# Second block's attention: softmax normalised after the values product instead of before the transposes

## The edit

The exponentials are transposed as they are. The reciprocals of a pair's two sums are spread by TensorE over 64 partitions each (the column broadcast as weights, the identity as the moving matrix) into columns 128 to 255 of the bank of the pair before, VectorE copies that to `sp`, and it multiplies the values product by it in place of the copy to `HH`. The mask is added to the scores by a second matmul of the identity and the mask into PSUM. The sink takes no column any more: it bounds the maximum, and ScalarE makes its exponential of one column, which VectorE adds to the sums. ScalarE alternates exponentials and copies of transposes. The values of pair `i-2` and the spread for pair `i-1` are made in one step.

```diff
             def pe_scores(self, pe, u):
...
-                mms(pe, b[:, 0:n], [(lq, lk)]).then_inc(st.pe("scores", u), 1)
+                t = pe.matmul(b[:, 0:n], lq, lk, start=True, stop=not (h < 4 and q < 2))
+                if h < 4 and q < 2:
+                    m0 = 128 * (1 - q)
+                    t = pe.matmul(b[:, m0:m0 + 128], ident, con_(f"win{q}"), start=False, stop=True)
+                t.then_inc(st.pe("scores", u), 1)
...
             def pe_turn(self, pe, u):
...
-                st.wait_ge(pe, "p", u)
+                st.wait_ge(pe, "exp", u)
...
             def pe_values(self, pe, u):
                 st = self.st
+                o = bank_of(pe, st, self.ro, "o", u)
+                if u >= 0:
+                    t = self.pe_pair(pe, u, o)
+                if u + 2 < len(self.units):
+                    st.wait_ge(pe, "rd", u + 2)
+                    for r in range(2):
+                        t = pe.matmul(o[64 * r:64 * r + 64, 128:256], self.col("rd", u + 2 + r).broadcast_to([P, 64]), ident, start=True, stop=True)
+                t.then_inc(st.pe("o", u), 1)
...
-                    for u in self.pair(i):
-                        self.act_rest(act, u)
-                    for u in self.pair(i):
-                        self.act_exp(act, u)
-                    for u in self.pair(i - 1):
...
+                    for r in range(2):
+                        for u in self.pair(i)[r:r + 1]:
+                            self.act_exp(act, u)
+                        for u in self.pair(i - 1)[r:r + 1]:
+                            self.act_turned(act, u)
...
             def act_exp(self, act, u):
...
+                act.activation(self.pr[u % 4][:, 0:n], bank[self.ro.of["s", u][0]][:, 0:n], ACT.Exp, bias=nm, accum_out=self.col("den", u)).then_inc(st.act("exp", u), 1)
+                st.at["evicted", ("s", u)] = st.at["exp", u]
                 if h < 4:
...
+                    act.activation(self.col("sink", u), par_(f"sink{self.l}", h), ACT.Exp, bias=nm).then_inc(st.act("sink", u), 1)
...
             def dve(self, dve):
...
+                    for u in self.pair(i - 1)[0:1]:
+                        self.dve_inverse(dve, u)
                     for ev in self.between[i][0:1]:
                         self.dve_late(dve, ev)
-                    if i >= 2:
...
-                        st.wait_ge(dve, "o", u)
-                        dve.tensor_copy(HH[:, c, 128 * q:128 * q + 128], bank[self.ro.of["o", u][0]][:, 0:128]).then_inc(st.dve("evicted", ("o", u)), 1)
-                    for u in self.pair(i):
...
-                        dve.reciprocal(rd, den).then_inc(st.dve("rd", u), 1)
-                        st.wait_ge(dve, "rd", u)
-                        dve.tensor_scalar(p[:, 0:n], p[:, 0:n], rd, None, MUL).then_inc(st.dve("p", u), 1)
+                    if i >= 1:
+                        self.dve_scaled(dve, 2 * i - 4)
...
             def dve_most(self, dve, u):
...
                 if h < 4:
-                    s = self.sc[self.kept(u)]
...
-                    if q < 2:
-                        m0, z0 = 128 * (1 - q), 128 * q
-                        dve.tensor_tensor(s[:, m0:m0 + 128], b[:, m0:m0 + 128], con_(f"win{q}"), ADD)
-                        dve.tensor_copy(s[:, z0:z0 + 128], b[:, z0:z0 + 128]).then_inc(st.dve("masked", u), 1)
-                    else:
-                        dve.tensor_copy(s[:, 0:n], b[:, 0:n]).then_inc(st.dve("evicted", ("s", u)), 1)
-                    dve.tensor_copy(s[:, n:n + 1], par_(f"sink{self.l}", h)).then_inc(st.dve("sink", u), 1)
...
-                    dve.tensor_reduce(nm, s[:, 0:n + 1], AX.X, MAX, negate=True).then_inc(st.dve("most", u), 1)
+                    most = self.col("most", u)
+                    dve.tensor_reduce(most, b[:, 0:n], AX.X, MAX, negate=True).then_inc(st.dve("most of keys", u), 1)
...
+                    dve.tensor_scalar(nm, most, self.no_sinks[:, h:h + 1], None, MIN).then_inc(st.dve("most", u), 1)
...
+            def dve_scaled(self, dve, u):
+                st = self.st
+                o = bank[self.ro.of["o", u][0]]
+                st.wait_ge(dve, "o", u)
+                if u >= 0:
+                    q, c, _ = self.units[u]
+                    st.wait_ge(dve, "spread", u)
+                    dve.tensor_tensor(HH[:, c, 128 * q:128 * q + 128], o[:, 0:128], self.sp[u // 2 % 2], MUL).then_inc(st.dve("evicted", ("o", u)), 1)
+                if u + 2 < len(self.units):
+                    st.wait_ge(dve, "shared keys")
+                    dve.tensor_copy(self.sp[u // 2 % 2 - 1], o[:, 128:256]).then_inc(st.dve("spread", u + 2), 1)
+                    st.at["evicted", ("o", u)] = st.at["spread", u + 2]
+
+            def dve_inverse(self, dve, u):
+                st = self.st
+                den = self.col("den", u, 2)
+                if self.heads(u)[1] < 4:
...
+                    dve.tensor_tensor(den, den, self.col("sink", u, 2), ADD).then_inc(st.dve("whole", u), 1)
...
+                dve.reciprocal(self.col("rd", u, 2), den).then_inc(st.dve("rd", u), 1)
```

More of the change, by code:

```diff
@@ L1866, in __init__ @@
                 self.buf2 = [work[:, WORK - CW * (i + 1):WORK - CW * i] for i in range(3)]
-                self.sc = [work[:, WORK - CW + 516 * i:WORK - CW + 516 * i + 516] for i in range(2)]
                 wk, at = area(scratch)
-                self.pr = [wk(516) for _ in range(4)]
+                self.pr = [wk(512) for _ in range(4)]
+                self.sp = [self.kr[:, 128 * i:128 * i + 128] for i in range(2)]
                 self.pT = [work[:, WORK - 3 * CW + 512 * i:WORK - 3 * CW + 512 * i + 512] for i in range(4)]
                 assert at[0] <= WORK - 3 * CW
-                self.s4 = [small[:, 16 + 4 * i:20 + 4 * i] for i in range(5)]
+                self.cols = [k8(small[:, 16 + 10 * i:26 + 10 * i], 2) for i in range(3)]
+                self.no_sinks = small[:, 46:50]
                 ro = self.ro = Rota(list(range(8)))
@@ L1941, in __init__ @@
                                 put(1, (3, 4), "t", u)
-                        if j == 2 and i >= 2:
+                        if j == 2 and i >= 1:
                             put(2, (5,) if both else (5, 6), "o", 2 * i - 4)
@@ L2170, in pe_values, with pe_pair @@
                 st = self.st
+                o = bank_of(pe, st, self.ro, "o", u)
[6 more added lines that the diff above has]
+                t.then_inc(st.pe("o", u), 1)
+            def pe_pair(self, pe, u, o):
+                st = self.st
                 _, h, n, k0 = self.heads(u)
-                o = bank_of(pe, st, self.ro, "o", u)
                 if h < 4:
@@ L2190, in pe_values @@
                                       start=j == 0, stop=j == n // P - 1)
-                t.then_inc(st.pe("o", u), 1)
+                return t
             def act_part(self, act, name, part):
@@ L2279, in act_late, with act_turned @@
                     act.activation(self.vC[:, h, :], bank[self.ro.of["uv", h][0]][:, :], ACT.Copy).then_inc(st.act("evicted", ("uv", h)), 1)
[L2281 to L2286, removed]
+            def act_turned(self, act, u):
+                st, n = self.st, self.heads(u)[2]
+                st.wait_ge(act, "turned", u)
+                if u >= 4:
+                    st.wait_ge(act, "o", u // 2 * 2 - 4)
+                act.activation(self.pT[u % 4][:, 0:n], bank[self.ro.of["t", u][0]][:, 0:n], ACT.Copy).then_inc(st.act("evicted", ("t", u)), 1)
             def act_exp(self, act, u):
@@ L2290, in act_exp @@
                 q, h, n, k0 = self.heads(u)
-                s4, p = self.s4[u % 5], self.pr[u % 4]
-                nm, den = s4[:, 0:1], s4[:, 1:2]
+                nm = self.col("less", u)
                 st.wait_ge(act, "most", u)
@@ L2295, in act_exp, with col @@
                     st.wait_ge(act, "turned", u - 4)
+                act.activation(self.pr[u % 4][:, 0:n], bank[self.ro.of["s", u][0]][:, 0:n], ACT.Exp, bias=nm, accum_out=self.col("den", u)).then_inc(st.act("exp", u), 1)
+                st.at["evicted", ("s", u)] = st.at["exp", u]
                 if h < 4:
-                    s = self.sc[self.kept(u)]
-                    act.activation(p[:, 0:n + 1], s[:, 0:n + 1], ACT.Exp, bias=nm, accum_out=den).then_inc(st.act("exp", u), 1)
-                else:
[L2300 to L2308, removed]
+                    act.activation(self.col("sink", u), par_(f"sink{self.l}", h), ACT.Exp, bias=nm).then_inc(st.act("sink", u), 1)
+            def col(self, name, u, n=1):
+                i = ("most", "less", "den", "sink", "rd").index(name)
+                return self.cols[u // 2 % 3][:, i, u % 2:u % 2 + n]
             def scratch_free(self, eng):
@@ L2394, in dve @@
                 dve.tensor_scalar(small[:, 0:1], par_(f"qn{l}"), 0.125, None, MUL).then_inc(st.dve("gq"), 1)
+                dve.tensor_scalar(self.no_sinks, par_(f"sink{l}", 0, 4), -1.0, None, MUL).then_inc(st.dve("no sinks"), 1)
                 for ev in self.events:
@@ L2408, in dve @@
```

(46 more changed lines are left out.)

## The program it belongs to

```python
# A: window attention with a sink, 4 heads of 64; keys are 256 tokens and 256 context tokens
s_loc = jnp.where(valid, s_loc, NEG_INF)          # |k - q| <= 128
p = softmax(concatenate([s_loc, s_ctx, sink_logit], -1))
out = p[..., :n_loc] @ vb + p[..., n_loc:n_loc + n_ctx] @ v_ctx
# context queries of A: softmax over [context keys, sink]
# B: p = softmax(q k^T / 8); out = p v          4 heads of 64
# C: p = softmax((q_nope k_nope + q_rope k_rope) * 96 ** -0.5); out = p v    8 heads of 96, values of 64
y = concatenate([y_a, y_b, y_c], -1) @ w_out
```

## The kernel as it stood

| | us |
|---|---|
| median of 3 executions | 1886.42 |
| lowest to highest | 1884.93 to 1895.74 |
| span of the profiled execution | 1879.1 |
| PE busy in the span | 1715.1 (91%) |
| DVE busy | 974.5 (52%) |
| ACT busy | 632.9 (34%) |

### Profiler output for the unedited kernel

The page is one execution under the profiler, slowest core; times in us unless marked ns, Lnnn a source line. Parts: engine busy times, 40 slices in busy tenths (PEclk is TensorE's granted clock), DMA queues, the critical chain, the costliest instruction groups (busy, mean ns, idle before and its releaser), DMA issues.

```text
span 1879.1 us, 22752 instructions
## 1 busy us (share of the span) xinstructions
PE 1715.1 (91%) x9160; PEld 1188.7 (63%) x9160; DVE 974.5 (52%) x1830; ACT 632.9 (34%) x1099; POOL 22.7 (1%) x22
## 2 busy tenths in 40 slices
PE   7999877999997779989988999999999799889998
PEld 6665532444675334447545778888888674678886
DVE  6882400003344000144677676887677857675555
ACT  2142211122322112132366544222233525655443
POOL 2000000000000000000000000000000100000000
PEclk9999898999999889999999989999999899999999
DMA  9978799999857999982100113454454120034540
GB/s 383 407 320 338 291 407 421 421 421 422 370 217 318 413 414 417 422 371 90 68 23 1 46 46 134 168 205 187 182 210 168 62 96 23 23 127 160 185 157 23
DMA packets 62900, 430.05 MB, mean 229 GB/s; under 512 B 6592, under 2 KB 10816, under 8 KB 10944
## 3 DMA queue, kind: packets, MB, share of 16 engines
q1 hardware_dynamic: 62784, 428.48, 57.0%
HBM read 427.40 MB, written 1.05 MB: 228 GB/s over the span
## 4 chain that ended last, share of the span: by engine, by line
PE 66%; DVE 14%; DMA 11%; ACT 7%; issue 2%; SPq 1%; POOL 0%; DVEq 0%; ACTq 0%; POOLq 0%
PE bank L292 13%; PE bank L1148 12%; PE bank L296 8%; PE bank L298 8%; PE bank L297 8%; DMA ring<-in_ws_dram 8%; DMA work<-in_ws_dram 3%; DVE ring_halves L2553 3%; PE bank L331 3%; ACT work_halves L2547 2%; DVE work L438 1%; PE bank L2166 1%; PE bank L2189 1%; PE bank L636 1%; PE bank L2661 1%
## 5 line engine op out<-in xcount | busy, mean ns | idle before, releaser
L296 PE MATMUL bank<-work_halves 128*128 128x512 f32 (+1 forms) x1088 | 394.4, 363 | 17.0 <-DVE HH_halves L2016 4.8
L298 PE MATMUL bank<-work_halves,ring_halves 128*128 128x512 f32 (+1 forms) x1088 | 387.2, 356 | 0.0
L297 PE MATMUL bank<-HH_halves,work_halves 128*128 128x512 f32 (+1 forms) x832 | 287.7, 346 | 0.0
L1148 PE MATMUL bank<-ring,work 128*32 128x512 f32 (+2 forms) x848 | 260.4, 652 | 20.1 <-DMA work<-in_ws_dram 10.6
L1148 PE MATMUL bank<-work 128*32 128x512 f32 (+2 forms) x688 | 224.1, 644 | 32.8 <-DMA ring<-in_ws_dram 19.8
L296 PEld LDWEIGHTS bank<-work_halves 128*128 128x128 f32 x1088 | 208.4, 192 | 52.5 <-DVE HH_halves L2016 6.6
L298 PEld LDWEIGHTS bank<-work_halves,ring_halves 128*128 128x128 f32 x1088 | 208.2, 191 | 28.1
L2553 DVE TENSOR_TENSOR ring_halves<-ring,work_halves 128x2048 fp32r<-128x2048 f32 x72 | 163.6, 2288 | 47.9 <-ACT work_halves L2547 47.9
L297 PEld LDWEIGHTS bank<-HH_halves,work_halves 128*128 128x128 f32 x832 | 160.4, 193 | 19.9 <-issue 1.7
L1426 DVE TENSOR_TENSOR work<-work,bank 128x512 f32<-128x512 f32 x14 | 9.6, 688 | 301.2 <-PE bank L1148 301.2
L2547 ACT ACTIVATE work_halves<-ring 128x2048 fp32r<-128x2048 f32 x72 | 135.8, 1906 | 29.6 <-PE bank L298 27.8
(11 more groups left out here) (380 smaller groups left out, 2519.0 us busy)
## 6 DMA issues: line engine op xcount, KB each, us to landing
ring<-in_ws_dram SPq DMA_DIRECT2D x280, 1024.0 KB, 10.1
work<-in_ws_dram SPq DMA_DIRECT2D x124, 1024.0 KB, 17.9
con<-in_con_dram SPq DMA_DIRECT2D x1, 1177.0 KB, 30.9
XX<-in_xT_dram SPq DMA_DIRECT2D x1, 1024.0 KB, 9.8
XX<-in_cT_dram SPq DMA_DIRECT2D x1, 1024.0 KB, 20.2
out_dram<-XX SPq DMA_DIRECT2D x1, 512.0 KB, 3.6
out_dram<-XX SPq DMA_DIRECT2D x2, 256.0 KB, 2.5
par<-in_par_dram SPq DMA_DIRECT2D x1, 338.0 KB, 2.9
```

What stands on the lines that cost most here:

```text
L296: pe.matmul(out, l[0], r[0], start=start, stop=False)
L297: pe.matmul(out, l[0], r[1], start=False, stop=False)
L298: return pe.matmul(out, l[1], r[0], start=False, stop=stop)
L1148: m = pe.matmul(b[c, :], left[:, k, c], ring_of(self.w[i])[:, 512 * k:512 * k + 512], start=first and k == 0, stop=last and k == 3, skip_g ...
```

## Forecast, written ahead of the run

Pace was set by a VectorE and ScalarE chain in layer 0's masked turns and by TensorE alone in later ones. At most 24 us gained less 22 us of added TensorE work gave 2 us faster: 1884 us, range 1872 to 1896.

## On the chip

Run time stayed within half a per cent, up by 0.45%.

| | before | after |
|---|---|---|
| median, us | 1888.26 | 1897.12 |
| lowest, us | 1884.93 | 1893.74 |
| span of the profiled execution, us | 1879.1 | 1896.4 |
| PE / DVE / ACT busy, us | 1715.1 / 974.5 / 632.9 | 1742.6 / 937.0 / 630.5 |
| mean granted TensorE clock | 0.966 | 0.961 |

The ratio after to before is 1.0045, 95% interval [1.0032, 1.0059]: 8.5 us slower. The spans of the two profiled executions stand 17.3 us apart, twice as much: that of before is 5.8 us under the lowest time of its kernel, that of after belongs to an execution of 1899.19 us. So stages are compared here, not spans. One of the ten executions of after was slow, 2041.19 us at a granted clock of 0.828, and the ratio leaves it out. PE is busy 28 us longer, DVE 38 us less.

A forecast was written before the change was run, and what follows sets the result against it.

The forecast's parts named there:

- a gain of 24 us: Both layers' 48 pairs: at most 24 us from taking VectorE's weight multiplication and mask steps out of the chain.
- 22 us of added work on TensorE: Both layers: spreads 12 us over 48 pairs, masks 4 us for 16 units, lost overlap 6 us for eight pairs.
- the case that had a chance of 0.85: Whole kernel: time within 1% of before, chance 0.85; faster by over 1% had 0.09, slower 0.06.
- 12 us in layer 0's last 24 pairs: Layer 0, about 957 to 1045 us: 88 us against 76 at TensorE's pace, so 12 us to be had.
- the same again for the other 24 pairs: The other 24 of both layers' 48 pairs: the same gain assumed, making 24 us at most.
- the stalls at the splits: Turns where weight chunks are split: the splits stay, and their stalls count as half mended within the 24 us.
- strongest way to the slow side: TensorE waits in order for reciprocals behind VectorE's 2.3 us split; stalls stay, only added work shows: 1900 us.
- The spreads: TensorE, every pair: four instructions to spread the reciprocals, estimated 0.26 us, 12 us over 48 pairs.
- The masks: TensorE, masked units: a 128-column mask matmul takes 0.24 us, 4 us for 16 units, besides possible lost overlap.
- the lost overlap of two heads: Masked pairs: a 128-row mask between two heads' 64-row scores may end their overlap, 0.7 us each, 6 us for eight.
- the chain through VectorE and ScalarE: Layer 0's masked turns: this chain sets the pace, 10.68 us for three pairs, against 9.54 in later TensorE-paced turns.

## Looking back

### Why the prediction was wrong

The prediction was 1884 us, 1872 to 1896, and 2 us faster: a gain of 24 us less 22 us of added work on TensorE. Measured were 1897.12 us against 1888.26, 8.5 us slower by the ratio 1.0045 [1.0032, 1.0059]. That the change lies within 1%, the case that had a chance of 0.85, does not bear out the sum: its terms are small against the whole, and the gain in it was off by more than the change itself.

- **Main cause: the turns in which weight chunks are split.** In them VectorE waits for ScalarE's part of the split (1.2 us in the first of them) and is held 2.3 us by its own, and after the change both the row maxima and the reciprocals for which TensorE waits in program order stood behind it. In the profiles these ten turns are 4.7 us longer than before (27.61 against 25.13 us in layer 0, 21.86 against 19.65 in layer 1). With the split alone moved behind maxima and reciprocals the kernel took 1884.15 us, 13.0 less; the same move in the kernel before gave 5.0 less, 1883.55. In that order the change costs nothing measurable. The two gains differ by 8 us, as much as the slowdown, though the intervals of the runs leave some 4 us either way.
- **Second cause: the masks.** With the mask back on VectorE the kernel took 1886.72 us, 10.4 less, and with the split late as well 1877.33 against 1884.15, 6.8 less; in the profiles the two attentions give back 5.4 us. The masked turns are longer than before by 2.15 us in layer 0 (nine turns) and by 4.25 in layer 1 (five turns), of which 1.6 is a stretch of lower clock. So either cause put right alone takes the slowdown away.
- **The step that failed** is the size of the gain, in two places. The prediction found 12 us in layer 0's last 24 pairs and took the same again for the other 24 pairs without a row. The profile of before has TensorE idle before transposes for 14.0 us in both attentions, 10.1 of them in layer 0, so about 4 in the rest and not 12. And it took the stalls at the splits as half mended. The turns with splits lost 6.1 and 4.4 us against the pace of TensorE before the change, 8.2 and 5.7 after it: 3.4 us more instead of about 5 less. All that TensorE waited for other engines from 900 to 1660 us fell from 42.4 to 32.3 us: 10 us of waiting went, not 24.
- **The path was named.** TensorE waiting in order for reciprocals behind a 2.3 us split was the prediction's strongest way to the slow side, at 1900 us, near what came. The figure was not worked out: the added 22 us alone on 1886 would be 1908. The mechanism was right in part: with the spreads and their wait left out, 10.8 of the 13.9 us lost at the splits stayed, which is mostly the maxima behind the split.
- **The added work was near, with one term too small.** The spreads were priced at 0.26 us a pair and take 0.22, 10.6 us over 48 pairs; with them left out the kernel took 1884.44 us, 12.7 less, waits included. The masks were priced at 10 us, 4 for the matmuls and 6 for the lost overlap of two heads. The trace has 2.94 us a masked pair against 1.06 to 1.18 without a mask: 1.8 us each, 14 us for eight. A mask's matmul is 0.42 us between the scores, not 0.24, and the overlap is worth 1.04 us a pair, not 0.7. With the masks behind both heads' scores, where a mask's matmul takes 0.27 us, the kernel took 1889.31 us, 7.8 less.
- **Where the chain was relieved the gain came, and was spent.** In layer 0's masked turns the chain through VectorE and ScalarE is gone, and TensorE is all that is on it; but its own work grew past the old pace, 11.39 us for three pairs against 10.68. In the turns without mask 9.54 us became 9.72, less than the 0.66 us of the three spreads.
- **Undoing the masks and the split order together** gave 1877.33 us, ratio to before 0.9935 [0.9915, 0.9954]. About 5 us of that is the split order, which the kernel before gains as well; against it with the split late, 1883.55, the rest of the change saves 6.2 us: the weights turned unscaled, the results multiplied when leaving PSUM and the sink as an exponential.

What stays open: why the granted clock falls where it does. In the turns with splits it fell to its lower level twice in the profile of before and three times in that of after, so part of the 3.4 us is clock, and no run here separates it.

### What to carry to other kernels

When a normalisation moves behind the product, the reciprocal stops being VectorE's private step and becomes an operand for which TensorE waits in program order: look at what VectorE does ahead of it in each turn, bulk work above all, and put that behind the maxima and reciprocals. Before work is moved to an engine with idle time, count the idle time turn by turn; here TensorE had 10.68 - 9.54 = 1.1 us of it in three pairs, and the masked pair among them took 1.8 us more. And keep matmuls that run side by side next to each other: a full-height matmul between two half-height ones cost 1.04 us of their overlap beside its own 0.42 us.

### What the runs showed of the hardware

Two 64-row matmuls of 512 columns, on the lower and the upper 64 partitions, take 1.06 us together when they stand next to each other, and 1.05 us each when a 128-row matmul stands between them. The Trainium skill, "TensorE: Matmul & The Clock Gate", Part 3, says that matmuls in different row groups run at the same time while all matmuls start and end in program order; the rows of after and of the run with the masks last agree, with 2.94 us a masked pair against 1.06 for the scores alone.

A stall of TensorE costs more than itself where the granted clock falls after it, and it did so after some stalls and not after others. The stretches of after around the splits of layer 0 and in layer 1, and then those of the run with the split late (stretch, its us, then busy us and instructions of PE, PEld, DVE, ACT and POOL, granted clock, DMA share, GB/s):

```profile
1001.00:1012.00 11.00, 8.28 (x82) 6.10 (x81) 6.52 (x16) 7.48 (x17) 0.00 (x0) 1.00 0.00 0
1012.00:1018.00 6.00, 6.00 (x29) 3.82 (x29) 2.34 (x7) 4.19 (x10) 0.00 (x0) 0.72 0.02 4
...
1584.00:1590.00 6.00, 6.00 (x34) 2.62 (x33) 4.60 (x11) 2.42 (x6) 0.00 (x0) 0.99 0.00 0
1590.00:1596.00 6.00, 6.00 (x36) 3.25 (x36) 1.61 (x5) 3.25 (x9) 0.00 (x0) 0.73 0.00 0
...
1632.00:1640.00 8.00, 6.25 (x53) 4.02 (x50) 4.54 (x8) 5.04 (x10) 0.00 (x0) 1.00 0.01 2
1640.00:1655.00 15.00, 14.18 (x138) 10.22 (x137) 7.16 (x20) 10.51 (x25) 0.00 (x0) 1.00 0.00 0
```
```profile
1007.00:1013.00 6.00, 6.00 (x56) 3.77 (x55) 3.82 (x7) 5.35 (x13) 0.00 (x0) 1.00 0.01 3
1013.00:1019.00 6.00, 5.96 (x56) 4.39 (x56) 3.88 (x12) 4.72 (x10) 0.00 (x0) 1.00 0.00 1
```

After TensorE stood idle for 2.7 of 11 us the mean granted clock of the next 6 us was 0.72, a mixture of its two levels of 1.2 and 2.4 GHz, and scores of 1.91 us took 2.56. Without the stall the clock stayed at 1.00, the upper level. So part of the 13.0 us that the late split gave back is clock. But after the last stall of that profile, 1.75 of 8 us, the clock stayed at 1.00, and from 1590 to 1596 us it was 0.73 although TensorE had been busy all of the 6 us before. Why these differ is not shown here.
